# Head loop of a gMLP/mLSTM decoder step: the stages of the mLSTM chunks and the projection units interleaved in another order

## What was changed

Before, EVENTS has 27 places per head, three for each job, with one unit behind most of them. Now it has 19: stage 0 of a job in a place of its own, and stage 1 of a job followed directly by stage 2 of the job before. The samples are the last job and not the fifth. Each of the 8 sample sequences goes with stage 0 of one chunk, in place of stages 0 and 2 of the first four jobs. VectorE's last scaling of a job (`scaled`) moves into stage 0 of the next job. The mix of the second third of the positions moves behind unit 22. The places hold these units: 1, 1, 2, 1, 1, 2, 1, 1, 1, 2, 1, 1, 1, 2, 1, 1, 1, 2, 1.

```diff
--- before.py
+++ after.py
@@ -1430,13 +1430,19 @@
             w_in_ = head_w_in
             c_in = [cnt("h_c_in0"), cnt("h_c_in1")]
             c_out = [cnt("h_c_out0"), cnt("h_c_out1")]
-            JOBS = [0, 1, 2, 3, "S", 4, 5, 6, 7]
+            JOBS = [0, 1, 2, 3, 4, 5, 6, 7, "S"]
             NJ = len(JOBS)
 
+            SLOTS = [[(0, 0)], [(0, 1)]]
+            for p in range(1, NJ):
+                SLOTS += [[(p, 0)], [(p, 1), (p - 1, 2)]]
+            SLOTS.append([(NJ - 1, 2)])
+
             EVENTS, unit = [], 0
-            for gap in range(3 * NJ):
-                EVENTS.append(("stage", gap // 3, gap % 3))
-                while unit < ((gap + 1) * 8 + 8) // 9:
+            for gap, slot in enumerate(SLOTS):
+                for p, stage in slot:
+                    EVENTS.append(("stage", p, stage))
+                while unit < ((gap + 1) * 24 + 8) // len(SLOTS):
                     EVENTS.append(("unit", unit, None))
                     unit += 1
 
@@ -1447,7 +1453,7 @@
 
             def seq_at(p, stage):
 
-                return 2 * p + stage // 2 if p < 4 and stage != 1 else None
+                return p if p < NSEQ and stage == 0 else None
 
             def zc_out(n, w):
                 t0 = UNITS[n][0]
@@ -1634,14 +1640,14 @@
                         for kind, a, s in EVENTS:
                             if kind == "stage":
                                 (stage0, stage1, stage2)[s](h, a)
-                                if (a, s) == (NJ - 1, 1):
-                                    mixed_high(h, 1)
                             else:
                                 unit(h, a)
                                 if a % 3 == 1:
                                     split(h, a // 3 + 8)
                                 if a == 21:
                                     mixed_high(h, 0)
+                                if a == 22:
+                                    mixed_high(h, 1)
                         mixed_high(h, 2)
                         if not last:
                             split(h + 1, 0)
@@ -1758,7 +1764,9 @@
                         dve.wait_ge(*K["s0"](h * NJ + p + 1))
                         mask = M["neg_mask"] if chunk else M["neg_diag"]
                         dve.tensor_tensor(ex[0:L, 0:L], mask[:, :], ps[0:L, 3, 128:128 + L], ALU.subtract).then_inc(K["e_ready"].sem, 1)
-                        if p == 0:
+                        if p:
+                            scaled(h, p - 1)
+                        else:
                             state_n(h)
                         b = seq_at(p, 0)
                         if b is not None:
@@ -1792,15 +1800,13 @@
                             dve.scalar_tensor_tensor(out=C[:, :, :], in0=C[:, :, :], scalar=ap_[:, c:c + 1],
                                                      in1=ps[:, 6:8, 0:DH + 1], op0=ALU.mult,
                                                      op1=ALU.add).then_inc(K["c_upd"].sem, 1)
+
+                    def scaled(h, p):
+                        L = place(p)[3]
                         dve.wait_ge(*K["rs_ready"](h * NJ + p + 1))
                         link(dve.tensor_scalar(den[0:L, 0:1], var[0:L, 1:2], den[0:L, 1:2], None, ALU.mult))
                         dve.tensor_scalar(num[0:L, 0:DH], num[0:L, 0:DH], hmv[0:L, 0:1], den[0:L, 0:1], ALU.subtract, ALU.mult
                                           ).then_inc(K["h_ready"].sem, 1)
-
-                    def stage2(h, p):
-                        b = seq_at(p, 2)
-                        if b is not None:
-                            sequence(h, b)
 
                     def unit(h, u):
                         tile, n = divmod(u, 3)
@@ -1845,15 +1851,19 @@
                         prep(h, 0)
                         for kind, a, s in EVENTS:
                             if kind == "stage":
-                                (stage0, stage1, stage2)[s](h, a)
-                                if (a, s) == (NJ - 1, 1):
-                                    mix(h, 1)
+                                if s == 0:
+                                    stage0(h, a)
+                                if s == 1:
+                                    stage1(h, a)
                             else:
                                 unit(h, a)
                                 if a % 3 == 1:
                                     split(h, a // 3 + 8)
                                 if a == 21:
+                                    scaled(h, NJ - 1)
                                     mix(h, 0)
+                                if a == 22:
+                                    mix(h, 1)
                         dve.tensor_copy(M["np_out"][:, :, bass.ds(h, 1)], C[:, :, DH:DH + 1]).then_inc(*own.one())
                         mix(h, 2)
                         for u, (m, n) in enumerate(OUT_ORDER):
@@ -1886,12 +1896,8 @@
                         s = b % 2
                         pe.wait_ge(*K["prep"](h * 8 + b + 1))
                         pe.wait_ge(*c_in[s](h * 64 + 16 * (b // 2 + 1)))
-                        if b:
-                            pe.wait_ge(*K["seq_upd"](h * 8 + b))
-                        if stage == 0 and p:
+                        if p:
                             pe.wait_ge(*K["c_upd"](h * 8 + p))
-                        if stage == 2:
-                            pe.wait_ge(*K["c_upd"](h * 8 + p + 1))
                         for i in range(2):
                             pe.matmul(ps[0:64, 7, 0:DH + 1], q[:, i, SEQ:T], cs[:, s, i, :], start=(i == 0), stop=(i == 1))
                         for i in range(2):
@@ -1908,10 +1914,12 @@
                     def stage0(h, p):
                         chunk, c, t0, L, tt = place(p)
                         if chunk:
-                            if p:
-                                pe.wait_ge(*K["h_kept"](h * NJ + p))
+                            if p == 0:
+                                pe.wait_ge(*K["kw_done"](h * NJ + 1))
+                            elif p == 1:
+                                pe.wait_ge(*K["inter_done"](h * 8 + 1))
                             else:
-                                pe.wait_ge(*K["kw_done"](h * NJ + 1))
+                                pe.wait_ge(*K["h_kept"](h * NJ + p - 1))
                             for i in range(2):
                                 ins = pe.transpose(ps[:, 4, 128 * i:128 * i + 128], kk[:, i, t0:t0 + L], ident[:, :])
                             ins.then_inc(K["kT"].sem, 1)
@@ -1945,8 +1953,7 @@
                             pe.sem_inc(K["passed"].sem, 1)
                         ins = pe.matmul(ps[0:L, 5, 0:DH + 1], st[0:L, 0:L], vx[0:L, tt, :], start=True, stop=True)
                         if chunk:
-                            if p < 4:
-                                pe.wait_ge(*K["seq_upd"](h * 8 + 2 * p + 1))
+                            pe.wait_ge(*K["seq_upd"](h * 8 + p + 1))
                             for i in range(2):
                                 ins = pe.matmul(ps[:, 6 + i, 0:DH + 1], kw[:, 128 * i:128 * i + 128], vx[:, tt, :],
                                                 start=True, stop=True)
@@ -1955,8 +1962,8 @@
                     def stage2(h, p):
                         chunk, c, t0, L, tt = place(p)
                         pe.wait_ge(*K["h_ready"](h * NJ + p + 1))
-                        if chunk:
-                            pe.wait_ge(*K["inter_done"](h * 8 + c + 1))
+                        if p < 7:
+                            pe.wait_ge(*K["inter_done"](h * 8 + p + 2))
                         else:
                             pe.wait_ge(*K["h_kept"](h * NJ + p))
                         if not chunk:
@@ -1964,7 +1971,6 @@
                         for i in range(2):
                             ins = pe.transpose(ps[:, 4, 128 * i:128 * i + L], num[0:L, 128 * i:128 * i + 128], ident[0:L, 0:L])
                         ins.then_inc(K["s2"].sem, 1)
-                        sequence(h, p, 2)
 
                     def unit(h, u):
                         tile, n = divmod(u, 3)
```

## The computation

```python
def step(carry, inp):                       # one chunk, all heads
    C, n, m = carry
    qb, kb, vb, ib, lfb = inp
    ...
    s = jnp.einsum('blhd,bshd->bhls', qb, kb) * jnp.exp(Dm - m_t[..., None])
    num = (w_inter[..., None] * jnp.einsum('blhd,bhde->bhle', qb, C)
           + jnp.einsum('bhls,bshe->bhle', s, vb))
    den = w_inter * jnp.einsum('blhd,bhd->bhl', qb, n) + jnp.sum(s, axis=-1)
    h = num / jnp.maximum(jnp.abs(den), jnp.exp(-m_t))[..., None]
    ...
    kw = kb * jnp.swapaxes(jnp.exp(g - m_new[..., None]), 1, 2)[..., None]
    C_new = a_prev[..., None, None] * C + jnp.einsum('bshd,bshe->bhde', kw, vb)
    return (C_new, n_new, m_new), jnp.swapaxes(h, 1, 2)

# token_mixer
hn = (ht - mu) * lax.rsqrt(var + EPS) * norm_g
y_b = jax.nn.sigmoid(o) * hn.reshape(B, T, MLSTM_W)
mix = jax.nn.sigmoid(g_a) * y_a + jax.nn.sigmoid(g_b) * y_b
out = mix @ w_out
```

## The kernel as it stood

| | |
|---|---|
| time, median of 3 runs | 3016.11 us (3016.05 to 3017.38) |
| the profiled execution | 3018.74 us, span 3017.0 us |
| PE busy | 2869.1 us, 95% of the span |
| VectorE (DVE) busy | 1452.0 us, 48% |
| ScalarE (ACT) busy | 866.0 us, 29% |
| mean granted clock of PE | 0.974 of full speed |
| a split of half a weight pair, 128x1024 | 1.05 us on ACT (L1555), 1.22 us on DVE (L1684) |
| a DVE operation on 128x384 (L738) | 0.53 us |
| a table load of ACT | 1.28 us |

### Its profile

How to read it: one execution, slowest core, us unless ns; L and a number is a source line. 1 busy time by engine, 2 the same in 40 slices (tenths; PEclk the granted TensorE clock), 3 DMA queues, 4 the chain that set the end, 5 groups by cost and what they waited for, 6 DMA issues and landing times. The chain is left out here.

```text
span 3017.0 us, 44375 instructions
## 1 busy us (share of the span) xinstructions
PE 2869.1 (95%) x17489; PEld 2753.6 (91%) x17489; DVE 1452.0 (48%) x3014; ACT 866.0 (29%) x1396; POOL 131.2 (4%) x190
## 2 busy tenths in 40 slices
PE   5899999999998999999999999999899999999997
PEld 4799999999998999889988988998799999999996
DVE  4655545445435644336345433634674433344346
ACT  5422222222213412332333233233431111111114
POOL 2100000000003010000000000000200000000002
PEclk7999999999999999999999999999999999999998
DMA  6123222232211122212111221211111111111111
GB/s 229 51 90 98 97 95 86 97 97 83 70 43 29 43 80 72 74 32 68 50 56 32 65 74 32 68 50 56 47 45 42 56 42 42 42 42 42 42 42 60
DMA packets 167523, 192.98 MB, mean 64 GB/s; under 512 B 7760, under 2 KB 157036, under 8 KB 167349
## 3 DMA queue, kind: packets, MB, share of 16 engines
q1 hardware_dynamic: 166962, 191.12, 19.9%
q10 hardware_dynamic: 342, 0.15, 0.0%
q0 software_dynamic: 96, 0.00, 0.0%
HBM read 172.38 MB, written 18.87 MB: 63 GB/s over the span
## 5 line engine op out<-in xcount | busy, mean ns | idle before, releaser
L521 DVE SCALAR_TENSOR_TENSOR xT<-ps,gate_p,xT 128x384 f32<-128x384 f32 (+1 forms) x624 | 348.2, 571 | 115.5 <-PE ps L801 97.5
L907 PE MATMUL ps<-hhi,mw_hi 128*128 128x384 f32 (+1 forms) x1152 | 393.9, 342 | 9.5 <-DVE mw_lo L1684 7.4
L908 PE MATMUL ps<-hlo,mw_hi 128*128 128x384 f32 (+1 forms) x1152 | 380.8, 331 | 0.0
L909 PE MATMUL ps<-hhi,mw_lo 128*128 128x384 f32 (+1 forms) x1152 | 380.3, 330 | 0.0
L738 DVE TENSOR_TENSOR hf<-st,ps 128x384 f32<-128x384 f32 x132 | 70.2, 532 | 642.4 <-PE ps L822 640.4
L820 PE MATMUL ps<-hhi,wa_hi 128*128 128x384 f32 (+1 forms) x1056 | 350.0, 331 | 16.5 <-DVE wa_lo L728 13.6
L821 PE MATMUL ps<-hlo,wa_hi 128*128 128x384 f32 (+1 forms) x1056 | 347.6, 329 | 0.0
L822 PE MATMUL ps<-hhi,wa_lo 128*128 128x384 f32 (+1 forms) x1056 | 347.2, 329 | 0.0
L820 PE MATMUL ps<-hhi,wb_hi 128*128 128x384 f32 (+1 forms) x1056 | 346.2, 328 | 0.3 <-DVE wb_lo L728 0.3
L822 PE MATMUL ps<-hhi,wb_lo 128*128 128x384 f32 (+1 forms) x1056 | 346.0, 328 | 0.0
L821 PE MATMUL ps<-hlo,wb_hi 128*128 128x384 f32 (+1 forms) x1056 | 345.9, 328 | 0.0
(11 more groups left out here) (295 smaller groups left out, 5166.7 us busy)
## 6 DMA issues: line engine op xcount, KB each, us to landing
ada_raw<-in_w_ada SPq DMA_DIRECT2D x36, 1024.0 KB, 5.1
mw_raw<-in_w_in SPq DMA_DIRECT2D x32, 1024.0 KB, 5.9
wa_raw<-in_w_ffn_in SPq DMA_DIRECT2D x22, 1024.0 KB, 5.1
wb_raw<-in_w_ffn_in SPq DMA_DIRECT2D x22, 1024.0 KB, 5.2
wo_raw<-in_w_ffn_out SPq DMA_DIRECT2D x22, 1024.0 KB, 5.0
ada_raw<-in_w_ada_final SPq DMA_DIRECT2D x8, 1024.0 KB, 5.3
cs<-in_state_mlstm_C SPq DMA_DIRECT2D x32, 256.0 KB, 2.8
out_C_sample<-cs SPq DMA_DIRECT2D x32, 256.0 KB, 2.2
```

The lines of the kernel that those rows point to most:

```text
L521: ins = dve.scalar_tensor_tensor(out=xT[:, m, t0:t0 + wp], in0=ps[:, bank, 0:wp], scalar=gate_p[:, m:m + 1], in1=xT[:, m, t0:t0 + wp], op0 ...
L907: pe.matmul(out, wh, xh, start=(j == 0), stop=False)
L908: pe.matmul(out, wh, xl, start=False, stop=False)
L909: ins = pe.matmul(out, wl, xh, start=False, stop=(j == last))
```

## Expected

PE was taken to bound the head loop; 34 us removed less 24 us added gave 10 us, and small waits between sequences made it 12 us less: 3004 us, range 2991 to 3017.

## On the chip

The kernel now needs 1.2% less time.

The changed kernel takes 2981.14 us, the median of 4 runs (2979.18 to 2984.06), against 3016.49 us before: a ratio of 0.9883, 95% interval 0.9866 to 0.9900, or 35 us less. The profiled execution has a span of 2980.9 us against 3017.0 us.

What follows compares the result with a forecast made beforehand.

Steps and rivals of the forecast that it cites:

- The direction: Whole kernel: faster at chance 0.63, same 0.26, slower 0.11.
- The new wait for `inter`: Stage 2 directly behind stage 1: PE waits for ScalarE's copy of inter, 4 us a head, 16 us added.
- the end of a head: Behind units 21 and 22: VectorE's squeezed work lengthens PE's wait for the mixed low part, 2 us a head, 8 us added.
- the small waits between sequences: PE between sequences: a few small waits go too, taking the gain from 10 to 12 us.
- fewer entries: PE's changes between units and stages: 8 fewer per head, 32 in all at 0.19 us, 6 us removed.
- The removed waits: Stage 2's wait for its own chunk's scaled numerator, 24.2 us, and next stage 0's for the q copy, 3.8 us, both go.

## Review

### Why the prediction was wrong

The forecast was 3004 us, between 2991 and 3017, with 12 us of gain; measured were 2981.14 us and 35 us. The direction was right, the size was not.

**The main cause.** The gain is time in which PE waited, and time in which it ran at half clock (granted 1.2 GHz in place of 2.4) behind such waits. Before, PE came to the transposes of a chunk's result one unit after that chunk's stage 1, while VectorE and GpSimd were still normalising it; 24.2 us of waits. With stage 2 put one chunk later they are gone. In the two profiled executions the waits in and around the head loop fell from 51.6 to 30.7 us and the time at half clock from 58.0 to 30.7 us: 20.9 + 27.3 / 2 = 34.6 us, against 36.1 us between the spans, of which 1.9 us stand ahead of the loop. What confirms it:
- Three waits a head put into the changed kernel, without any work, made it take 3030.3 us, more than the kernel before, and the time at half clock in three heads rose from 20.5 to 37.5 us, as much as the kernel before has there.
- With the old order and all of its 27 places, and only stage 2 freed from the wait by transposing the numerator unnormalised, the kernel took 2996.8 us, 20 us less than before.
- In the eight kernels that were profiled three heads last from 736.9 to 794.0 us; less the waits and half of the half-clock time it is 724.6 to 729.6 us in each of them.

**Where the forecast and the traces part.** The forecast had 12 us, the account of the traces has 34.6 us. The clock, put at nothing, gave 13.7 us. The new wait for `inter` took 7.1 us less than forecast, the end of a head 6.2 us less, and the small waits between sequences gave 1.6 us more than the 2 us put down for them. The 6 us for fewer entries did not come: 12 + 13.7 + 7.1 + 6.2 + 1.6 - 6 = 34.6.

**The removed waits: right.** I said that the waits for the numerator (24.2 us) and for the copy into q (3.8 us) would go, and both went.

**The clock: left out, the largest miss.** The sum took a wait at its length. In the trace of before, which I had, the granted clock is 0.51 in the 3.4 us behind a wait of 1.96 us, and PE does 13 matmuls there in place of 22 to 24. Less time at half clock came to 13.7 us between the two kernels. In the first three heads of before, 30.7 of the 37.5 us at half clock begin within 1 us of the end of a wait for the numerator of 1.96 or 2.10 us, and none of these stretches is left in the changed kernel. The Trainium skill, TensorE: Matmul & The Clock Gate, section "Part 1: The HAM clock gate (the "warmup" mystery)", says that a gate sets the clock by how busy PE has been recently; by that rule, the trace agrees for the four drops to 1.2 GHz in the first two heads of the kernel before (at 1335.0, 1372.6, 1594.4 and 1632.0 us), which all begin within 1 us of the end of a wait of 1.96 to 2.10 us. It does not settle the drops of the changed kernel at the start of its first three heads (at 1215.9, 1468.5 and 1721.1 us), ahead of which PE had waited for only 0.65 us.

**Entries into the stages: 6 us forecast, none measured.** An entry is a change of PE from the units to a stage. I counted 8 entries less per head at 0.19 us each, from the longer distance between the first two matmuls of a unit. Less the waits and half of the half-clock time, three heads are 728.9 us before and 728.8 us after. With stage 2 in a place of its own, one unit behind stage 1, in four of the chunks of the changed kernel, which makes 4 entries more per head, the kernel took 2964.7 us and this rest was 725.9 us. What the longer first distance consists of was not tried; saving some of them saves nothing that shows. At 0.19 us each, the entries saved would make 3.4 us over three heads; the rest varies by 5 us over the eight kernels, so a cost of that size is not excluded, and a large one is. The count was wrong too: 2 of the 27 places run into the next stage without a unit between, so there were 25 entries and now are 19, 6 less per head. Fewer places alone, with the samples last and stage 2 still on its own chunk, made the kernel slower, 3038.9 us, since PE then waited 35.8 us for ScalarE's copy into q.

**The wait for `inter`: right in mechanism, 16 us forecast, 8.9 us measured.** Behind stage 1 PE waits 1.17 us at the two chunks where ScalarE has a split to do, 0.23 us at two where it has none and 0.17 us at one, 3.0 us a head; I had put 1.4 and 0.4 us, 4 us a head, and I had multiplied by four heads. In the fourth head, which is written out behind the loop, the view of waits has no such wait. Its timeline of ACT in the changed kernel has the table load elsewhere:

```profile
2053.13 0.40 ACT L1591 ACTIVATE ex<-ex,tk 128x128 f32<-128x128 f32 x1
2053.55 1.28 ACT L1581 ACT_TABLE_LOAD   x1
2058.47 0.49 ACT L1581 ACTIVATE gate_tmp<-ps 128x384 f32<-128x384 f32 x1 [3.64 <-PE ps L909]
```

The table load stands directly behind the exponential there, during the unit; in the loop's heads it stands behind the end of the unit (5.00 us idle, then 1.28 us of load). That this is why the wait is missing is argued from the rows and not shown; no run moved the load alone. The Trainium skill, ScalarE: Activation LUTs, section "What ACT_TABLE_LOAD costs", gives about 1283 ns for the load itself, and the trace has 1.28 us.

**The end of a head: 8 us forecast, 1.8 us measured** (the wait for the mixed low part from 3.7 to 4.3 us, and 1.2 us once for an activation). That VectorE is squeezed is true: in the first head it works nearly without a gap from the scaling of the samples to the mix. But the longest wait there is 1.16 us in each head of the loop, against 0.7 to 1.2 us before, so the 11 us against 9 us of my estimate were too wide apart. The squeeze is real when PE arrives earlier: with the numerator left unnormalised in the old order this wait rose to 16.5 us.

**The place of the samples.** Alone, with the sequences moved, it made the kernel 0.17% slower (3021.6 us), so by itself it is no gain. It did change where the clock falls: three heads of that kernel have 6.6 us more of waits than before, and 20.5 us at half clock in place of 37.5.

What stays open: why some waits of nearly 2 us are followed by a drop of the clock and others are not (in the loop of the kernel before, those of 1.96 and 2.10 us are and those of 1.98 us are not, in every head); and why the clock falls for 6.8 us at the start of a head behind a wait of 0.65 us. The kernel before does that in one of its first three heads, the changed kernel in all three, and the one with stage 2 of four chunks in a place of its own again in one.

### What to carry to other kernels

Where PE is the bound, give each of its steps that depends on a chain through other engines more of PE's own work to stand behind than the chain lasts; here that was had by taking the step from the chunk before. Then look at what is now directly behind what, since the merged place brought a wait of its own here, and a unit between removed it (2981 to 2965 us). Price a wait of PE above its length, but do not take the surcharge for fixed: waits that were added cost about a third more (8.5 us on 24.5 us), those that the change removed about half more (8.5 us on 16.4 us in three heads), and with the samples moved alone the half-clock time fell while the waits rose. The number of places or switches cost nothing that could be measured; count the waits, not the switches.

### What the runs showed of the hardware

- A wait of PE of about 2 to 3 us can be followed by 3.4 or 6.8 us at 1.2 GHz; in the kernel before, PE is busy throughout the 3.4 us behind a wait of 1.96 us, at a granted clock of 0.51. Behind another of 1.98 us in the same kernel the clock stayed at 1.00. The clock also fell where PE had waited for only 0.65 us (granted 0.50 from 1215.9 to 1222.7 us in the changed kernel).
- The same ScalarE code has its table load ahead of the wait for PE in the head that is written out (2053.55 us, during the unit) and behind it in the loop (1288.67 us). PE's wait for `inter` is 8.9 us in the three heads of the loop and is not there in the fourth. No run moved the load alone.
- The eight profiled kernels entered the head loop between 1212.7 and 1218.1 us, although the code ahead of it is the same in all; differences of a few microseconds between two single spans say nothing. Ahead of the loop the kernel before has 71.7 us at half clock and the changed kernel 85.3 us, and yet the kernel before is 1.9 us longer there: counting half of the half-clock time as lost comes out in the head loop, and does not come out ahead of it.
